# Attention scores with queries on the partitions and tokens along the rows, probabilities turned afterwards, and turned mLSTM queries on two column tiles

## The chip, the cores and the metric

The kernel runs on all 8 cores of one Trainium2 chip. Each core computes 64 of the 512 output tokens and shares nothing with the others but memory. The time is that of the slowest core, in microseconds on the device, as the median of several runs. TensorE (PE) multiplies, VectorE (DVE) and ScalarE (ACT) work elementwise, GpSimd (POOL) helps and issues gathers, SyncE (SP) issues most loads.

## The reference, cut to what matters

A decoder block in fp32. Four mLSTM heads and four retention heads share one input projection, and a product-key expert layer follows.

```
a = rmsnorm(meta tokens and x)
mq, mk, mv, mo, rq, rk, rv, rg, gates = split(a @ w_in)
# mLSTM, for query t and token s <= t (F: running sum of log_sigmoid(f), i: input gate)
S[t, s]  = (mq_t . mk_s) * d^-0.5 * exp(F_t - F_s + i_s - m_t)
h_m[t]   = sum_s S[t, s] mv_s / max(|sum_s S[t, s]|, exp(-m_t))
# retention
R[t, s]  = (rot(rq)_t . rot(rk)_s) * d^-0.5 * gamma_h^(t - s)
h_r[t]   = sum_s R[t, s] rv_s
y = concat(head_norm(sigmoid(mo) * h_m), silu(rg) * head_norm(h_r)) @ w_out
# per token and peer head: 16 of 16384 experts by product keys
out = rmsnorm(h + y + sum_k softmax(top)_k * gelu(u_k . x) * v_k)
```

## The kernel before, in words

A core has its 64 own queries (NQ) and up to 544 tokens (TOK = 32 + 4 x 128), all normed and turned once, so that the model dimension lies on the partitions: `xt_h` and `xt_l`, the high and low parts of fp32 in fp32r. A product of two fp32 operands at fp32r speed is three matmuls, high by high, high by low and low by high (`three`, whose inner line is L933; most of PE's rows carry that line and are told apart by their tiles).

The mLSTM keys are never formed. A head's queries are multiplied with its turned key weights ("turned queries", `qp`: 8 chunks of the model dimension by 4 heads x 64 queries), and then with the tokens. The values are not formed either: the probabilities weigh the normed token rows (`xn_h`, `xn_l`; `weighted_tokens`), and the result goes through the value weights (`head_values`). The retention keys are formed, 544 columns a head in two halves (`retention_keys`), rotated on DVE (`turn_keys`), and multiplied with the rotated queries (`retention_scores`).

Scores before the change have tokens on the partitions, in five tiles (32 and four times 128), and 256 columns of 4 heads x 64 queries. That is the form in which `weighted_tokens` wants the probabilities. Gate terms and floors are spread over the partitions by products of four-row operands (L1043), and the row sums for the denominators are a product with ones (`denominators`, L1078, L1081), turned by L1133.

Each engine's order is written out by hand, with semaphores between them. PE: own queries; gates; keys of head 0; turned queries (L1024); keys 1; gate terms (L1038, L1043); memory scores; keys 2; retention scores 0 and 1 (L1063); keys 3; scores 2; the output gates of the own tokens (`own_columns_times`, L954, on two column tiles: 64 stationary columns that write 64 partitions each); scores 3; weighted tokens of the mLSTM group; denominators; the first two chunks of the retention group; head values; the rest; output projection; expert queries; and at the end one product pair a gathered expert row (L1217). ACT makes high parts (L475 of the key blocks, L479 of the turned queries, L468 of the token rows, L521 of the probabilities) and the exponentials (L505, L506 in the gates' chain); DVE makes low parts (L709, L734, L766), the gates' chain (L684 to L702) and rotations (L723 to L725, L750 to L753); POOL makes the low parts of the four key blocks (L396) and then issues 64 gathers (L429). SP loads weight blocks in the order of their use through a ring of 8, each load waiting until its place is free. The gathers read 67 MB; the first needs the first expert's index, made on DVE from the expert queries.

## Time and profile before

| | |
|---|---|
| median of 3 runs | 371.4 us (365.37 to 372.69) |
| profiled execution | 362.76 us |
| its span on the slowest core (5) | 360.7 us |
| spans of cores 0 to 7 | 359.0, 357.5, 360.3, 359.0, 356.9, 360.7, 357.6, 360.1 us |
| busy: PE, weight loads, DVE, ACT, POOL | 262.7, 136.8, 185.3, 102.5, 80.4 us |
| DMA | 102 MB, 283 GB/s on the mean |

The span runs from the first to the last instruction of a core. Busy times are averages over stages with different limits and don't say what bounds a stage. The chain that ended last is followed back from the last instruction, at each step to what released it.

### The profile page before, as it was taken

The page shows a single profiled execution, that of the slowest core. Times are in us where ns is not written, and L with a number is a line of the kernel's source. Part 1 is how long each engine was busy: PE and PEld are TensorE (multiplying, and loading weights), DVE is VectorE, ACT ScalarE, POOL GpSimd, SP SyncE. Part 2 cuts the span into 40 slices and gives each one's busy share as a digit, 9 for nine tenths or more (in the row PEclk, how much of TensorE's full clock was granted, in tenths as well). Part 3 has the DMA queues.
Part 4 walks back from the last instruction along what each step waited for, and adds up shares of the span by engine and source line. Part 5 has one row for each costly group of instructions (what it writes and reads, how often), then busy time and mean ns, then how long its engine had stood idle before and what let it go on. Part 6 is the DMA issues. An engine that isn't in the chain of part 4 may idle for free.

```text
span 360.7 us, 3767 instructions; the slowest of 8 cores (356.9 to 360.7 us)
## 1 busy us (share of the span) xinstructions
PE 262.7 (73%) x1394; PEld 136.8 (38%) x1394; DVE 185.3 (51%) x420; ACT 102.5 (28%) x255; POOL 80.4 (22%) x78
## 2 busy tenths in 40 slices
PE   4969999999999998687656650855644566665663
PEld 1428999997799953353100000100001100000100
DVE  1753799653351111889543369644379344444442
ACT  4646602030311222325222232321124222222223
POOL 1002403020000000440823331633332533332000
PEclk9999998999999999989965566765555755555556
DMA  6999507712999997299999999999999999999981
GB/s 169 323 311 344 201 0 213 255 61 86 298 313 327 359 328 245 49 302 337 331 340 340 343 344 343 345 341 323 346 316 337 343 343 342 342 343 346 329 328 29
DMA packets 19469, 102.03 MB, mean 283 GB/s; under 512 B 2261, under 2 KB 2517, under 8 KB 11258
## 3 DMA queue, kind: packets, MB, share of 16 engines
q0 software_dynamic: 9216, 67.11, 54.5%
q1 hardware_dynamic: 10154, 34.54, 29.6%
q8 instruction: 11, 0.18, 0.2%
q10 hardware_dynamic: 80, 0.13, 0.1%
q14 instruction: 8, 0.07, 0.0%
HBM read 101.51 MB, written 0.26 MB: 282 GB/s over the span
## 4 chain that ended last, share of the span: by engine, by line
DMA 49%; PE 35%; DVE 6%; ACT 3%; POOL 3%; issue 2%; SPq 0%; POOLq 0%; DVEq 0%
DMA rows<-in_w_experts,eidx 43%; PE ps L933 18%; DMA raw<-in_w_blocks 4%; PE ps L1217 3%; DVE rows L896 3%; PE ps L954 2%; PE ps L1107 2%; PE ps L1148 2%; PE ps L1024 2%; POOL rows L429 2%; PE ps L1063 1%; DMA xf<-in_x_keys 1%; PE ps L1176 1%; PE ps L968 1%; ACT diag L605 1%
## 5 line engine op out<-in xcount | busy, mean ns | idle before, releaser
L1217 PE MATMUL ps<-rows,diag 128*64 128x512 f32 x256 | 109.3, 960 | 77.1 <-ACT diag L605 76.9
L896 DVE SCALAR_TENSOR_TENSOR rows<-rows,hg 128x1024 f32<-128x1024 f32 x64 | 77.8, 1226 | 87.6 <-DMA rows<-in_w_experts,eidx 87.5
L429 POOL DMA_INDIRECT rows<-in_w_experts,eidx x64 | 67.3, 1052 | 185.6 <-PE ps L1217 109.6
L1217 PEld LDWEIGHTS ps<-rows,diag 128*64 128x64 f32 x256 | 18.2, 189 | 168.2 <-ACT diag L605 166.0
L600 ACT ACTIVATE acts<-dots,rstd 128x1 f32<-128x1 f32 x64 | 18.9, 295 | 125.5 <-DVE rows L896 125.4
L605 ACT ACTIVATE diag<-gmask,acts 128x64 f32<-128x64 f32 x64 | 22.3, 349 | 2.1
L396 POOL TENSOR_TENSOR wk_l<-raw,wk_h 128x1024 fp32r<-128x1024 f32 x4 | 10.4, 2590 | 48.7 <-ACT wk_h L475 48.7
L954 PE MATMUL ps<-raw,xq 128*64 128x512 f32 x64 | 17.2, 663 | 3.4 <-DMA raw<-in_w_blocks 3.4
L933 PE MATMUL ps<-xt_h,wk_h 128*128 128x272 f32 x64 | 18.7, 292 | 0.2
L933 PE MATMUL ps<-xt_h,wk_l 128*128 128x272 f32 x64 | 18.5, 288 | 0.0
L933 PE MATMUL ps<-xt_l,wk_h 128*128 128x272 f32 x64 | 18.4, 288 | 0.0
L933 PEld LDWEIGHTS ps<-xt_h,wk_h 128*128 128x128 f32 x64 | 12.1, 188 | 0.6 <-POOL wk_l L396 0.3
L933 PEld LDWEIGHTS ps<-xt_l,wk_h 128*128 128x128 f32 x64 | 12.0, 188 | 0.0
L933 PEld LDWEIGHTS ps<-xt_h,wk_l 128*128 128x128 f32 x64 | 12.0, 188 | 0.0
L933 PE MATMUL ps<-qp_h,xt_h 128*128 128x256 f32 (+1 forms) x40 | 12.0, 301 | 0.0
L933 PE MATMUL ps<-qp_l,xt_h 128*128 128x256 f32 (+1 forms) x40 | 12.0, 299 | 0.0
L933 PE MATMUL ps<-qp_h,xt_l 128*128 128x256 f32 (+1 forms) x40 | 11.9, 297 | 0.0
L654 DVE SCALAR_TENSOR_TENSOR xf<-xf,rstd,ps 128x1024 f32<-128x1024 f32 (+2 forms) x6 | 6.5, 1100 | 10.1 <-ACT rstd L460 10.1
L723 DVE TENSOR_TENSOR kshift<-ps,rope 64x544 f32<-64x544 f32 x8 | 5.8, 722 | 7.6 <-PE ps L933 4.3
L933 PE MATMUL ps<-pm_h,xn_h 128*128 128x256 f32 x32 | 9.1, 283 | 0.0
L933 PE MATMUL ps<-pr_h,xn_h 128*128 128x256 f32 x32 | 9.1, 283 | 0.0
L933 PE MATMUL ps<-pm_l,xn_h 128*128 128x256 f32 x32 | 9.0, 283 | 0.0
(211 smaller groups left out, 404.3 us busy)
## 6 DMA issues: line engine op xcount, KB each, us to landing
raw<-in_w_blocks SPq DMA_DIRECT2D x32, 512.0 KB, 14.1
wv<-in_w_blocks SPq DMA_DIRECT2D x16, 512.0 KB, 9.8
pq<-in_w_blocks SPq DMA_DIRECT2D x8, 512.0 KB, 10.4
xf<-in_x_keys SPq DMA_DIRECT2D x4, 512.0 KB, 8.7
rows<-in_w_experts,eidx POOLq DMA_INDIRECT x64, 23.2
ret<-in_ret SPq DMA_DIRECT2D x1, 640.0 KB, 4.8
rope<-in_rope SPq DMA_DIRECT2D x1, 544.0 KB, 15.1
wg<-in_w_gates SPq DMA_DIRECT2D x1, 256.0 KB, 13.0
```

Of the source, the lines that this page charges most:

```text
L396: nc.gpsimd.tensor_tensor(wk_l[:, h % 2, :], raw[:, ring_use(B_KR[h]) % RING, :], wk_h[:, h % 2, :].bitcast(F32), ALU.subtract).then_inc(k ...
L429: nc.gpsimd.indirect_dma_start(out=rows[:, n % GRING, :, :].rearrange("p a d -> p (a d)"), out_offset=None, in_=w_experts, in_offset=bass. ...
L600: link(nc.scalar.activation(acts[:, i, k:k + 1], dots[:, i, k:k + 1], ACT.Gelu, scale=norm2))
L605: nc.scalar.mul(diag[:, n % DRING, :], gmask[:, i % 2, k, :], acts[:, i, k:k + 1]).then_inc(diag_ready, 1)
L654: nc.vector.scalar_tensor_tensor(xf[0:r, t, cols], xf[0:r, t, cols], rstd[0:r, t:t + 1], gain1[0:r, cols], ALU.mult, ALU.mult).then_inc(do ...
L896: nc.vector.scalar_tensor_tensor(rows[:, n % GRING, 0, :], rows[:, n % GRING, 0, :], 1.0, hg[:, :], ALU.mult, ALU.mult, accum_out=dots[:, ...
L933: ins = nc.tensor.matmul(out_ap, s_, m_, start=first and i == 0, stop=last and i == 2)
L954: ins = nc.tensor.matmul(column_tile(bank, half), xq[:, k, :], w[:, half * 512:(half + 1) * 512], start=k == 0, stop=k == KD - 1)
L1024: ins = nc.tensor.matmul(ps[:, QP_BANK + k // 2, at:at + NQ], turned[h][:, k * P:(k + 1) * P], qT[:, 0, h * NQ:(h + 1) * NQ], start=True, ...
L1107: ins = nc.tensor.matmul(column_tile(V_BANK[g], odd)[:, pair(j)], paT[:, g, k, h * NQ:(h + 1) * NQ], w[h][:, k * P:(k + 1) * P], start=k = ...
L1148: ins = nc.tensor.matmul(column_tile(0, half), y[:, h, :], w[:, half * 512:(half + 1) * 512], start=False, stop=h == NH - 1)
L1217: ins = nc.tensor.matmul(column_tile(6, half), diag[:, n % DRING, :], rows[:, n % GRING, 1, half * 512:(half + 1) * 512], start=False, sto ...
```

## The change

The memory scores now have queries on the partitions: for each pair of heads (`j`) 128 rows, 2 x 64 queries, and 544 tokens along the row in two banks of 272 columns. The gates' token term is spread by a four-row product into banks of the same form (`spread_gates`), and enters ACT's exponential together with a per-partition bias (`own_col`); the causal mask is a product with a constant (`past`) on the last 64 tokens; one DVE instruction a pair multiplies scores and weights and sums the row. The retention scores take the same form, on two column tiles. Both sets of probabilities are then turned by ten PE transposes each (`turn_probs`), and split into high and low from PSUM. The product with ones and what belonged to it go. The turned queries are computed with the queries stationary (64 columns) and 512 columns of key weights moving, on two column tiles, copied by ACT (`query_part`) and turned back by 16 transposes, between the halves of the second head's keys.

Moved: on ACT the high token rows 0 to 2 go ahead of the own queries' copy, and the cast of the second key block (`split_high(1)`) goes ahead of the wait for the gates and their Exp; on DVE the low token rows go ahead of the gates' chain; POOL's mask and cast of ones go, so the third and fourth key blocks don't wait for them; SP's load of the decay table no longer waits for L1043, since the table has a place of its own; the first expert queries' load waits for the first group of weighted tokens alone.

The diff's core (removed bodies that stand in the code above are cut, and twelve columns of indentation):

```diff
@@ constants, SP and POOL @@
+S_BANK = [4, 6]
+U_BANK = [0, 2]
+OWN_AT = 288
+R_BANK = [4, 0]
+TURN_BANK = 6
+TURN_SMALL = 4
-PX_BANKS = [[0, 1, 2, 3], [4, 5, 7, 3]]
-O_BANK = 6
+PX_BANKS = [[2, 3, 0, 1], [5, 7, 6, 4]]
+O_BANK = 5
 V_BANK = [2, 1]
-Y_BANK = 6
+Y_BANK = 3
-sp.wait_ge(bc_done, 1)
...
-sp.wait_ge(den_done, 1)
-sp.wait_ge(pr_lo, 2)
+sp.wait_ge(pa_done, KD // 2)
...
-pool.wait_ge(const_loaded, 32)
-nc.gpsimd.tensor_copy(ones_r[:, :], consts[:, C_ONE:C_ONE + P]).then_inc(ones_ready, 1)
-pool.wait_ge(d_exp, 2)
-last = prob[:, KT - 1, :]
-nc.gpsimd.affine_select(out=per_head(last), in_=per_head(last), compare_op=ALU.is_ge, fill=0.0, base=OWN0,
-                        pattern=[[0, MH], [1, NQ]], channel_multiplier=-1).then_inc(d_mask, 1)
@@ ACT @@
+for n in range(3):
+    high_rows(n)
 act.wait_ge(w_used, KD)
 nc.scalar.copy(q_rows, ps[:, 4, :]).then_inc(q_rows_ready, 1)
 split_high(0)
-high_rows(0)
+high_rows(3)
+high_rows(4)
 act.wait_ge(q_tr, 1)
 nc.scalar.copy(qT[:, :, :].rearrange("p g (h q) -> p h g q", q=NQ), ps[:, 5, :].rearrange("p (h g q) -> p h g q", g=2, q=NQ)).then_inc(q_ready, 1)
-for n in range(1, KT):
-    high_rows(n)
+split_high(1)
 act.wait_ge(g_an, 1)
 link(nc.scalar.activation(g_rows[:, 2, :], g_rows[:, 2, :], ACT.Exp))
 nc.scalar.activation(g_rows[:, 2, :], g_rows[:, 2, :], ACT.Ln, bias=1.0).then_inc(g_ln, 1)
-split_high(1)
+for b in range(4):
+    act.wait_ge(qr_done, b + 1)
+    nc.scalar.copy(query_part[b], ps[:, QP_BANK + b, :]).then_inc(qr_ready, 1)
 for b in range(4):
     high_qp(b)
...
-def high_probs(dst, ready, done):
-    act.wait_ge(ready, 1)
-    nc.scalar.copy(dst[:, BIG, :], prob[:, BIG, :]).then_inc(done, 1)
-    act.wait_ge(ready, 2)
+split_high(2)
+def decay(j):
+    act.wait_ge(u_done, j + 1)
+    if j == 0:
+        act.wait_ge(xn_split, KT)
+    nc.scalar.activation(halves(prob[:, j, :]), both(U_BANK[j]), ACT.Exp, bias=own_col[:, j:j + 1]).then_inc(d_exp, 1)
+act.wait_ge(u_done, 1)
+link(nc.scalar.copy(own_col[:, 0:2], ps[:, 1, OWN_AT:OWN_AT + 2]))
+nc.scalar.activation(own_col[:, 2:4], ps[:, 1, OWN_AT + 2:OWN_AT + 4], ACT.Exp, scale=-1.0).then_inc(floor_ready, 1)
+decay(0)
+decay(1)
+def high_probs(dst, turned, done):
+    act.wait_ge(turned, 1)
+    nc.scalar.copy(dst[:, BIG, :], turned_big).then_inc(done, 1)
     for part in (THIRD_ROWS, FIRST_ROWS):
-        ins = nc.scalar.copy(dst[part, 0, :], prob[FIRST_ROWS, 0, :])
...
-split_high(2)
-high_probs(pm_h, p_ready, p_hi)
 split_high(3)
+high_probs(pm_h, p_turned, p_hi)
 act.wait_ge(w_used, blocks_used(B_V - 1))
 nc.scalar.activation(og[:, :, :].rearrange("p g n -> p (g n)"), ps[:, O_BANK, :], ACT.Exp, scale=-1.0)
 nc.scalar.copy(tmp[:, 1, :], ps[:, O_BANK, HQ:2 * HQ]).then_inc(o_ready, 1)
-high_probs(pr_h, pr_ready, pr_hi)
-for b in range(KD // 2):
-    read_weighted(0, b)
-act.wait_ge(den_done, 1)
-nc.scalar.activation(hden[:, :], ps[:, 0, 0:HQ], ACT.Abs).then_inc(den_read, 1)
+read_weighted(0, 0)
+read_weighted(0, 1)
+high_probs(pr_h, pr_turned, pr_hi)
+read_weighted(0, 2)
+read_weighted(0, 3)
 read_weighted(1, 0)
 head_rstd(0)
 read_weighted(1, 1)
-read_heads(0)
 read_weighted(1, 2)
 read_weighted(1, 3)
+read_heads(0)
 head_rstd(1)
@@ DVE @@
+for n, t in enumerate(NORM_OF):
+    r = ROWS[t]
+    dve.wait_ge(xn_hi, n + 1)
+    low_rows = xn_h[THIRD_ROWS, t, :] if t == 0 else xn_l[:, t, :]
+    nc.vector.tensor_tensor(low_rows, xf[0:r, t, :], xn_h[0:r, t, :].bitcast(F32), ALU.subtract).then_inc(xn_split, 1)
...
...
+past = consts[:, C_PAST:C_PAST + NQ]
+def weigh_memory(j):
+    dve.wait_ge(d_exp, j + 1)
+    link(nc.vector.tensor_tensor(prob[:, j, OWN], prob[:, j, OWN], past, ALU.mult))
+    dve.wait_ge(s_done, j + 1)
+    nc.vector.scalar_tensor_tensor(halves(prob[:, j, :]), both(S_BANK[j]), SCALE, halves(prob[:, j, :]), ALU.mult, ALU.mult,
+                                   accum_out=hsum[:, j:j + 1]).then_inc(p_ready, 1)
+def weigh_retention(j):
+    dve.wait_ge(sr_done, j + 1)
+    nc.vector.scalar_tensor_tensor(halves(ret[:, j, :]), both(R_BANK[j]), SCALE, halves(ret[:, j, :]), ALU.mult, ALU.mult).then_inc(pr_ready, 1)
...
-dve.wait_ge(s_done, KT)
-dve.wait_ge(d_exp, 2)
-dve.wait_ge(d_mask, 1)
-weigh_scores(prob, p_ready)
+weigh_memory(0)
+weigh_memory(1)
+dve.wait_ge(table_loaded, 48)
+weigh_retention(0)
+turn_keys(2)
+dve.wait_ge(floor_ready, 1)
+dve.wait_ge(p_ready, 2)
+link(nc.vector.scalar_tensor_tensor(hden[:, :], hsum[:, :], -1.0, hsum[:, :], ALU.mult, ALU.max))
+link(nc.vector.tensor_tensor(hden[:, :], hden[:, :], own_col[:, 2:4], ALU.max))
+link(nc.vector.reciprocal(rden[:, :], hden[:, :]))
 low_probs(pm_h, pm_l, p_hi, p_lo)
-for h in range(2, RH):
-    turn_keys(h)
-dve.wait_ge(table_loaded, 48)
-dve.wait_ge(sr_done, RH)
-dve.wait_ge(p_lo, 2)
-weigh_scores(ret, pr_ready)
-low_probs(pr_h, pr_l, pr_hi, pr_lo)
+turn_keys(3)
+weigh_retention(1)
...
-dve.wait_ge(den_read, 1)
-nc.vector.tensor_tensor(hden[:, :], hden[:, :], floor_bc[:, :], ALU.max).then_inc(den_ready, 1)
-dve.wait_ge(den_turned, 1)
-link(nc.vector.reciprocal(rden[:, :], ps[:, 0, HQ:HQ + 2]))
+low_probs(pr_h, pr_l, pr_hi, pr_lo)
@@ PE @@
+for j in range(2):
+    for half in range(2):
+        for odd in range(2):
+            h = 2 * j + odd
+            ins = nc.tensor.matmul(column_tile(QP_BANK + 2 * j + half, odd), qT[:, 0, h * NQ:(h + 1) * NQ], turned[h][:, half * 512:(half + 1) * 512],
+                                   start=True, stop=True)
+        ins.then_inc(qr_done, 1)
+retention_keys(1, range(0, 1))
+pe.wait_ge(qr_done, 4)
+pe.sem_inc(w_used, MH)
+pe.wait_ge(qr_ready, 4)
 for k in range(KD):
-    for h in range(MH):
-        at = (k % 2) * HQ + h * NQ
-        ins = nc.tensor.matmul(ps[:, QP_BANK + k // 2, at:at + NQ], turned[h][:, k * P:(k + 1) * P], qT[:, 0, h * NQ:(h + 1) * NQ],
-                               start=True, stop=True)
+    for j in range(2):
+        at = (k % 2) * HQ + j * P
+        part, in_part = query_part[2 * j + k // 4], slice(k % 4 * P, (k % 4 + 1) * P)
+        ins = nc.tensor.transpose(ps[:, QP_BANK + k // 2, at:at + P], part[:, in_part], ident[:, :])
     if k % 2 == 1:
         ins.then_inc(qp_done, 1)
-pe.wait_ge(qp_done, KD // 2)
-pe.sem_inc(w_used, MH)
-retention_keys(1)
-pe.wait_ge(g_u, 1)
+retention_keys(1, range(1, 2))
+def memory_scores(j):
+    for c in range(2):
+        cols = slice(c * KHALF, (c + 1) * KHALF)
+        for k in range(KD):
+            ins = three(ps[:, S_BANK[j] + c, 0:KHALF], (qp_h[:, k, pair(j)], qp_l[:, k, pair(j)]), (xt_h[:, k, cols], xt_l[:, k, cols]),
+                        k == 0, k == KD - 1)
+    ins.then_inc(s_done, 1)
+def spread_gates(j):
+    pe.wait_ge(k_turned, j + 1)
+    if j == 0:
+        pe.wait_ge(g_u, 1)
+        for odd in range(2):
+            part = slice(odd * NQ, (odd + 1) * NQ)
+            for n in range(2):
+                at = OWN_AT + 2 * n
+                nc.tensor.matmul(ps[part, 1, at:at + 2], own_rows[:, n, :], ident[0:MH, odd:MH:2], start=True, stop=True)
+    at = TOK + 2 * j * P + NQ
+    for c in range(2):
+        ins = nc.tensor.matmul(ps[:, U_BANK[j] + c, 0:KHALF], gconst[:, at:at + P], g_rows[:, 0, c * KHALF:(c + 1) * KHALF], start=True, stop=True)
+    ins.then_inc(u_done, 1)
+def retention_scores(j):
+    if j == 0:
+        pe.wait_ge(rot_ready, 1)
+        pe.wait_ge(p_ready, 1)
+    else:
+        pe.wait_ge(k_turned, RH)
+    for c in range(2):
+        for odd in range(2):
+            h = 2 * j + odd
+            ins = nc.tensor.matmul(ps[odd * NQ:(odd + 1) * NQ, R_BANK[j] + c, 0:KHALF], qrot[:, h * NQ:(h + 1) * NQ],
+                                   krot[:, odd, c * KHALF:(c + 1) * KHALF], start=True, stop=True)
+    ins.then_inc(sr_done, 1)
+def turn_probs(rows_of, turned_done):
+    for t in range(KT):
+        for j in range(2):
+            out_ap = turned_small[:, pair(j)] if t == 0 else turned_big[:, t - 1, pair(j)]
+            ins = nc.tensor.transpose(out_ap, rows_of[:, j, tile_cols(t)], ident[:, :])
+    ins.then_inc(turned_done, 1)
 pe.wait_ge(const_loaded, 32)
 pe.wait_ge(qp_lo, 4)
...
+memory_scores(0)
+spread_gates(0)
+memory_scores(1)
+spread_gates(1)
+retention_scores(0)
 retention_keys(2)
-retention_scores(0)
+retention_keys(3)
+pe.wait_ge(p_ready, 2)
+pe.wait_ge(pr_ready, 1)
+turn_probs(prob, p_turned)
+own_columns_times(B_O, O_BANK, range(KD))
 retention_scores(1)
-retention_keys(3)
-retention_scores(2)
-own_columns_times(B_O, O_BANK, range(KD))
-retention_scores(3)
...
-weighted_tokens(0, pm_h, pm_l, range(KD))
-pe.wait_ge(ones_ready, 1)
-pe.wait_ge(pa_ready, 1)
-denominators()
+weighted_tokens(0, pm_h, pm_l, range(KD // 2))
+pe.wait_ge(pr_ready, 2)
+turn_probs(ret, pr_turned)
+weighted_tokens(0, pm_h, pm_l, range(KD // 2, KD))
 pe.wait_ge(pr_lo, 2)
 weighted_tokens(1, pr_h, pr_l, range(2))
-pe.wait_ge(den_ready, 1)
-for j in range(2):
-    ins = nc.tensor.matmul(ps[:, 0, HQ + j:HQ + j + 1], hden[0:1, pair(j)], consts[0:1, C_ONE:C_ONE + 1], start=True, stop=True)
-ins.then_inc(den_turned, 1)
```

## Rows read from the trace of the kernel before

**Rows 1.** Page, the span in 40 equal slices: granted clock and DMA share.
```profile
PEclk9999998999999999989965566765555755555556
DMA  6999507712999997299999999999999999999981
```

**Rows 2.** The chain that ended last, in order of time: start, length, what.
```profile
39.14 7.11 PE ps L1024 x64
...
46.38 6.27 PE ps L933 x48
...
53.01 1.84 PE ps L1043 x16
54.84 21.86 PE ps L933 x168
76.71 2.53 PE ps L1063 x20
...
86.58 7.02 PE ps L954 x32
...
107.68 1.14 PE ps L1081 x8
...
111.94 0.53 PE ps L1133 x4
```

**Rows 3.** First gather on GpSimd (cores 5 and 6), and spans with mean clock.
```profile
147.64 1.11 POOL L429 DMA_INDIRECT rows<-in_w_experts,eidx x1 [70.17 <-DVE eidx L851]
144.51 1.11 POOL L429 DMA_INDIRECT rows<-in_w_experts,eidx x1 [70.16 <-DVE eidx L851]
...
core 5: 360.7 us, clock 0.776
core 6: 357.6 us, clock 0.769
```

**Rows 4.** The chain on core 0: four transposes of 128 x 128.
```profile
30.90 0.44 PE ps L1014 x4
```

**Rows 5.** DMA issues around 25 us: the second key block's, with its time to landing.
```profile
25.06 0.33 SPq L329 DMA_DIRECT2D raw<-in_w_blocks x1
...
raw<-in_w_blocks SPq DMA_DIRECT2D x1, 512.0 KB, 14.0
```

**Rows 6.** Timeline of ScalarE, core 5: start, length, line, operation, out<-in, idle before.
```profile
38.27 0.65 ACT L505 ACTIVATE g_rows<-g_rows 4x544 f32<-4x544 f32 x1
...
39.51 1.03 ACT L475 CAST wk_h<-raw 128x1024 fp32r<-128x1024 f32 x1
```

**Rows 7.** Timeline of VectorE, core 5.
```profile
39.71 0.71 DVE L695 SCALAR_TENSOR_TENSOR g_rows<-g_rows 4x544 f32<-4x544 f32 x1 [2.20 <-ACT g_rows L506]
...
47.72 2.49 DVE L709 TENSOR_TENSOR qp_l<-ps,qp_h 128x512 fp32r<-128x512 f32 x4
...
58.05 1.46 DVE L723 TENSOR_TENSOR kshift<-ps,rope 64x544 f32<-64x544 f32 x2
...
61.04 2.93 DVE L750 TENSOR_TENSOR tmp<-qT,rope 64x256 f32<-64x256 f32 x2
```

**Rows 8.** The key blocks' low halves on GpSimd to 60 us: shortest, median, longest, starts.
```profile
L396 POOL TENSOR_TENSOR wk_l<-raw,wk_h x2: 2393/2578/2762, 30.4 to 40.6; 128x1024 fp32r<-128x1024 f32 x2
```

**Rows 9.** Busy times in a stretch: PE, weight loads, DVE, ACT, POOL, granted clock, DMA.
```profile
57.00:59.30 2.30, 2.30 (x13) 2.30 (x13) 2.25 (x6) 1.25 (x2) 0.00 (x0) 0.50 0.90 320
```

**Rows 10.** Timeline of TensorE: products of few rows with 512 moving columns.
```profile
2.48 3.75 PE L974 MATMUL ps<-gain_row,one_row 1*128 1x512 f32 x4 [2.48 <-DMA gain_row<-in_gain]
...
145.39 1.13 PE L1201 MATMUL ps<-h_gained,consts 64*128 64x512 f32 x4
```

**Rows 11.** The chain, directly behind the first head values' column tiles.
```profile
116.11 0.32 PE ps L1092
```

**Rows 12.** Core 3: a piece of its chain, and its cast of the second key block.
```profile
52.01 1.84 PE ps L1043 x16
...
38.85 1.03 ACT L475 CAST wk_h<-raw 128x1024 fp32r<-128x1024 f32 x1
```

131 lines of the change are left out of this document (38 added, 93 removed).

## The prediction

> **What bounds the kernel now.** I read the page's slices first [rows 1]: from the eighteenth slice on, 153 us, the DMA digits stand at 9 while the clock granted to TensorE (PE) soon falls; ahead of that the clock is nearly always full and the DMA has pauses. So there are two stages with different limits. The chain that ended last names them [rows 2]: from 39 us to the gathers almost every piece is PE, one directly behind the other; then come the expert gathers by DMA. The change lies between 39 and 126 us, so PE instructions taken out there are worth their time, unless another engine becomes late. Does a gain there reach the end? Compare two cores [rows 3]: core 5 begins its first gather at 147.64 and spans 360.7 us, core 6 at 144.51 and 357.6. 3.13 us of start are 3.1 us of end; the gather stage keeps its length, and a saving passes through one for one. The profiled execution took 362.76 us, 2.06 more than its span and 8.64 below the median of 371.4 of the three runs; I take the microseconds off the median unscaled.
>
> **Turned queries.** Now 64 instructions (each fp32 product is two in the trace) take 7.11 us, 0.111 each [rows 2]: 128 stationary columns and only 64 moving ones. New are eight products of 64 stationary and 512 moving columns on two column tiles, 16 instructions. The output gates already run in that form: 32 in 7.02 us, 0.219 each, so 16 take 3.5. Then 16 transposes turn the result back; four now take 0.44 us [rows 4], so 1.8. Net 7.1 - 5.3 = 1.8 us less. ScalarE (ACT) must copy four banks between, half as wide as a key block and so some 0.6 us each, under the first half of the second head's keys (3.1 of 6.27 us): hidden.
>
> **What becomes late before the scores.** The change also moves ACT's cast of the second key block ahead of the gates' Exp. That block is issued at 25.06 and takes 14.0 to land [rows 5]: 39.06. Now ACT starts Exp at 38.27 and casts at 39.51, when the block is there [rows 6]. Afterwards it waits for 39.06, casts for 1.03, and Exp starts at 40.1, 1.8 later. VectorE (DVE) hangs on that: its gate rows start at 39.71 behind the logarithm, and behind them the low halves of the turned queries end at 47.72 + 2.49 = 50.2 [rows 7]; afterwards at 52.0. PE alone would come to the scores at 39.14 + 3.5 + 6.27 + 1.8 = 50.7. GpSimd (POOL) adds to that: its low half of the first key block took 2.39 us beside an idle DVE, the second 2.76 beside a busy one [rows 8], and DVE's low token rows now move beside the first: up to 0.4, 51.1. So PE waits about 0.9 us for DVE, and the scores begin at 52.05 instead of 54.84. The 2.8 us gained hold the removal of the four-row products that now stand there (1.84, and 0.35 of transposes ahead of them [rows 2]). The second block's low half is ready at 40.1 + 2.8 = 42.9, as PE finishes the queries at 42.6 to 43.0: no further wait. Of the moved token rows DVE does three in its idle time before the gates; the gates' first part may slip 1.4 us, within what ACT waits for the block anyway.
>
> **From the scores to the end of the weighted tokens.** Terms, all on PE:
> - Memory scores: of the chain's 168 instructions in 21.86 us, 120 are the scores and 48 a head's keys (6.27 the piece before), so 15.6. New: 96 products of 272 columns, twice those 48, 12.5. Saved 3.1. Of this 1.5 is clock: core 5 was at the lower level (granted 0.50, 1.2 of 2.4 GHz) from 57 to 59.3 us, with 13 matmuls in 2.3 us [rows 9] where 15.6 - 1.5 over 120, 0.118 each, gives 19; such a dip, some 3 us long, stands right behind the 2.2 us of four-row work.
> - Retention scores: now 40 instructions, 20 of them 2.53 [rows 2], 5.1 in all. New: 16 on column tiles with 272 moving columns, 0.219 x 272/512 = 0.116 each, 1.9. Saved 3.2.
> - Spreading the gates: eight small instructions at 0.06, as short as half of a four-row one's 0.115 (twice the stationary columns), 0.5; and four four-row products of 272 columns, eight instructions. Their nearest rows lie far apart: 1 x 512 took 3.75 for four, 0.47 for 272 columns, and 64 x 512 1.06 for four, 0.14 [rows 10]. I take 0.23, twice the price on column tiles, where two halves can run at once: 1.8. Added 2.3, between 1.6 and 4.3.
> - Denominators: eight products in 1.14, one more of 0.3, and the turn of 0.53 go [rows 2]; the row sums come out of DVE's product. Saved 2.0. The maximum and reciprocal left on DVE are done long before the head values.
> - Turning the probabilities: ten transposes twice, 0.11 each, less for the two of 32 columns. Added 2.1.
> - Going into and out of column tiles some six times more: the stacked product behind the head values takes 0.32 in the chain [rows 11] and 0.12 elsewhere. That includes a drain that is there anyway; I add 0.5 for six, with 1.2 as the bound.
>
> Sum: -3.1 - 3.2 + 2.3 - 2.0 + 2.1 + 0.5 = -3.4, and with the 2.8 ahead of it 6.2 us off core 5, of which 1.5 is the dip.
>
> **The covers.** The decay exponentials and products lie beside PE's keys of 6.1 to 6.3 us a head. DVE after the scores' start: keys turned 61.04 - 58.05 = 3.0, queries rotated 2.93 and two small ones of 0.4, keys turned again 3.0 [rows 7], free at 62. PE needs the first product only at 52.05 + 6.3 + 1.4 + 6.3 + 0.9 = 67: 4 us to spare, of which a mask and a product take 1. Thinner is this one: the turned probabilities pass an ACT cast as wide as a key block's (1.03) and a DVE subtraction (twice the 0.6 of a query bank), with three small ones of some 0.4, and a turn of keys (3.0) must follow before the second retention scores: 6.5 us under the output gates' 7.02 on PE. What it lacks is on the path. The second set has 6.2 us of weighted tokens over some 3.5. SyncE (SP) no longer waits for the four-row products with the table and the output gates' blocks; they land earlier, where the DMA's sixth slice stands at 0 [rows 1]. Later loads are released by events that all move with PE.
>
> **Which core ends last.** Core 3 had no dip and spans 359.0 us. Its scores begin at 52.01 + 1.84 = 53.85; afterwards, with the second key block there by the 38.85 at which its ACT casts [rows 12], 13.0 behind that as on core 5, at 51.85. It gains 2.0 + 3.4 - 1.5 = 3.9: 355.1. With no dip anywhere the slowest of eight so gives 360.7 - 355.1 = 5.6 us; a dip on a late core takes 1.5 back, 4.1. The four-row products stay, in stretches of 1.4 and 0.9 us instead of 2.2, so dips should be fewer, yet one is likely on some core: I take 4.4. 371.4 - 4.4 = 367.0, and 358.4 for a profiled execution.
>
> **Two rules of the Trainium skill.** On the cost of changing tiles, "TensorEngine Tiling (Array Packing)", Key Properties, says that a change of tiling mode drains the engine. By that the whole 0.32 of rows 11 would be paid at each change, six times 1.9 instead of 0.5, and the forecast would be 368.4; the row shows 0.2 over the usual 0.12. On the clock, "TensorE: Matmul & The Clock Gate", Part 4, says that transposes don't count as busy for the clock gate, which speaks against this change. That is rival 3, worked out from rows.
>
> **Rivals.**
> 1. The forecast, 367.0: chance 0.50.
> 2. Faster by over 2%: no dip (5.6), the wide four-row products at 0.14 instead of 0.23 (0.7 more), the second key block a microsecond earlier so that PE never waits (0.9 more): 7.2, 364.2, with its upper half past 2%. For it: a shorter thin stretch ahead of the scores. Against: all three are needed. 0.20.
> 3. Each of three new stretches of transposes (1.8, 1.1, 1.1 us) brings a dip of 1.5 us to a late core: 4.5 against 5.6, so 1.1 is left, 370.3. For it: the dip behind thin work in rows 9. Against: the first tokens' transposes lie in the second slice, at a full clock [rows 1]. 0.12.
> 4. Slower: ACT now stands in front of the second key block with the gates' Exp queued behind it, and DVE's gate rows and PE's scores behind that. Each microsecond that the block lands later is one on the path; from 39.06 + 4.4 = 43.5 the change loses, and at 44.5 the time is 372.4. For it: nothing else shields the gates. Against: 14.0 us to land would have to be 18.4. 0.08.
> 5. The gather stage takes the gain back, since eight cores share the memory: 371.4. Against: rows 3. 0.10.
>
> **How the numbers follow.** About 2% is what a measurement of this kernel can tell from no change. The range goes from 2 us below rival 2, for the spread of the three runs, to just under rival 4: 362.0 to 372.0; the gates' spreading at its dearest (2.0 more) and the tiles at theirs (0.7) stay inside. Faster by over 2%: half of rival 2, and 0.13 for terms of the forecast that are all too dear by a little, 0.23. Slower by over 2%: 0.06, for rival 4 at its far end and a broken cover. The rest, 0.71, lies within.
>
> **What would show it.** The profile after should have the turned queries in 3.5 us and 16 transposes in 1.8; ACT waiting for the second key block, and PE for DVE's low halves, just before the scores; scores of 12.5 us, retention scores of 0.9 each; no wait of PE at the second of these; the first gather 4 to 6 us earlier. I would be wrong if the cover under the output gates breaks, if the wide four-row products cost 0.47 each, or if the length from first gather to end changes.

## The result and the profile after

The changed kernel takes 361.03 us as the median of its runs, against 366.43 of the kernel before beside it: ratio 0.986 (95% interval 0.983 to 0.989), 4 to 6 us faster. The forecast was 367.0, in a range of 362.0 to 372.0: a gain of 1.2% came as 1.4%, but the forecast was counted from 371.4, and the measured time lies 1.0 below the range. In some executions of any kernel here the cores of one die run at a lower clock and the time is some per cent longer; by their length two of the three times known ahead (371.4 and 372.7) were such, the ratios leave them out, and stretches of a trace are read on the other cores.

The page's slices of the profiled execution (361.03 us), granted clock and DMA share, beside [rows 1]:

```profile
PEclk9989999999999999789755555955556655555555
DMA  7999964015999994699999999999999999999961
```

The 8 of the seventh slice, where the dip stood before, is gone; on this core the third slice has one, and from the fourth to the sixteenth all are 9. The new hole in the DMA at the seventh to ninth slice goes with the loads that no longer wait: the table is issued at 35.5 us instead of 54.9, and has landed.

The chain that ended last, now core 1's, in two stretches (start, length, what). It answers [rows 2, 4]:

```profile
42.07 3.65 PE ps L1031 x16
45.73 3.23 PE ps L937 x24
48.96 1.75 PE ps L1043 x16
...
59.76 0.33 PE ps L1066 x8
60.09 1.11 PE ps L1069 x4
61.20 6.23 PE ps L937 x48
67.44 1.11 PE ps L1069 x4
68.55 1.07 PE ps L1081 x8
69.61 12.28 PE ps L937 x96
81.90 1.09 PE ps L1090 x10
...
82.99 7.02 PE ps L958 x32
...
90.01 0.92 PE ps L1081 x8
```

L1031 are the turned queries, L1043 their turn back, L1066 and L1069 the gates' spreading, L1081 the retention scores (L1063 before), L1090 the turned probabilities, L958 the output gates (L954 before). Forecast against measured: 3.5 and 3.65; 1.8 and 1.75; scores 12.5 and twice 6.23; spreading 2.3 and 2.55; retention 1.9 and 1.99; turning 2.1 and 2.18. Between 82.99 + 7.02 and 90.01 nothing is missing: the thin cover held.

First gathers of cores 5 and 1, then the spans [rows 3]:

```profile
139.98 1.09 POOL L438 DMA_INDIRECT rows<-in_w_experts,eidx  x1 [70.27 <-DVE eidx L855]
142.99 1.09 POOL L438 DMA_INDIRECT rows<-in_w_experts,eidx  x1 [70.26 <-DVE eidx L855]
```

```profile
core 1: 359.1 us, clock 0.754
...
core 5: 355.9 us, clock 0.756
```

I cut the span in three, for all eight cores. Up to the start of the scores: 53.7 us on the mean before, 51.3 after. From there to the first gather: 91.4 before, 92.9 on the four cores with a dip of the clock; 89.4 to 89.5 after, on all eight, so 1.9 less, or 3.4 with the dip that is gone. From the gather to the end: 213.1 in the profile before, 216.0 in this one, a loss of 2.9; before_again, below, speaks for the chip as its cause.

What stands ahead of the scores, on core 1: DVE, then ACT, then POOL, which answer [rows 6 to 8, 12]:

```profile
33.65 3.68 DVE L694 TENSOR_TENSOR xn_l<-xf,xn_h 128x1024 fp32r<-128x1024 f32 x2 [0.85 <-ACT xn_h L477]
37.36 2.00 DVE L705 TENSOR_SCALAR g_rows<-ps,gb 4x272 f32<-4x272 f32 x4
...
41.22 0.71 DVE L712 SCALAR_TENSOR_TENSOR g_rows<-g_rows 4x544 f32<-4x544 f32 x1
```

```profile
40.09 1.05 ACT L484 CAST wk_h<-raw 128x1024 fp32r<-128x1024 f32 x1 [5.05 <-DMA raw<-in_w_blocks]
41.96 0.66 ACT L516 ACTIVATE g_rows<-g_rows 4x544 f32<-4x544 f32 x1 [0.82 <-DVE g_rows L712]
```

```profile
32.75 2.36 POOL L412 TENSOR_TENSOR wk_l<-raw,wk_h 128x1024 fp32r<-128x1024 f32 x1 [30.88 <-ACT wk_h L484]
41.22 2.94 POOL L412 TENSOR_TENSOR wk_l<-raw,wk_h 128x1024 fp32r<-128x1024 f32 x1 [6.11 <-ACT wk_h L484]
```

ACT waits for the second key block, as forecast. But the moved low token rows (L694) end only at 37.33, and DVE's gates (L705) begin behind them: 30.9 to 32.4 on the cores before, 33.9 to 37.4 now. A part of that slip is a hold. In the kernel before the rows stood where POOL was idle, and three took 3.50 (core 5):

```profile
52.61 3.50 DVE L734 TENSOR_TENSOR xn_l<-xf,xn_h 128x1024 fp32r<-128x1024 f32 x3
```

Now two take 3.68, begun while POOL worked on its first block (32.75 to 35.11). On all eight cores one of the moved rows takes 2.54 to 2.60 us instead of 1.21. The product L712, which lets PE write the turned queries over the gates' banks, ends at 41.93, and PE's 16 wait for it until 42.07 (0.4 to 0.6 us of wait on each core). On core 5, whose tokens came earlier, the scores begin at 50.49, on this one at 53.56.

One more pair, core 5: the first running maximum or sum (SCAN) on DVE, before and after, each with POOL's key block beside it (before 40.62 for 2.76 us, after 39.67 for 2.35):

```profile
41.20 3.32 DVE L697 TENSOR_TENSOR_SCAN g_rows<-g_rows 4x544 f32<-4x544 f32 x1
```

```profile
40.94 1.66 DVE L716 SCALAR_TENSOR_TENSOR g_rows<-g_rows 4x544 f32<-4x544 f32 x1 [1.88 <-ACT g_rows L517]
...
43.38 1.28 DVE L718 TENSOR_TENSOR_SCAN g_rows<-g_rows 4x544 f32<-4x544 f32 x1
```

Before, the scan began while POOL was at work (40.62 to 43.38) and took 3.32 instead of 1.28. After, the product ahead of it was held, to 42.60, by 0.95 (1.66 against 0.71). From Exp to the last low half of the queries the chain took 11.94 before and 10.84 after.

### The profile page after: what moved, and what is told of

It reads as the page before. It is cut to its first block, busy times and chain, and to the rows that moved or that the text cites. A ratio compares the mean times of both kernels' runs of the same rounds, so it can differ in the third digit from the quotient of the medians.

```text
span 359.1 us, 3606 instructions; the slowest of 8 cores (353.9 to 359.1 us)
## 1 busy us (share of the span) xinstructions
PE 259.3 (72%) x1316; PEld 128.0 (36%) x1316; DVE 180.8 (50%) x412; ACT 103.4 (29%) x258; POOL 78.4 (22%) x76
## 4 chain that ended last, share of the span: by engine, by line
DMA 49%; PE 32%; DVE 8%; ACT 4%; issue 3%; POOL 2%; SPq 1%; POOLq 0%; DVEq 0%
DMA rows<-in_w_experts,eidx 44%; PE ps L937 15%; DMA raw<-in_w_blocks 5%; PE ps L1237 4%; DVE rows L900 3%; PE ps L958 3%; PE ps L1131 2%; PE ps L1168 2%; POOL rows L438 2%; ACT xn_h L477 1%; PE ps L1196 1%; PE ps L1031 1%; ACT diag L621 1%; SPq L350 1%; PE ps L1116 1%
## 5 line engine op out<-in xcount | busy, mean ns | idle before, releaser
L1237 PE MATMUL ps<-rows,diag 128*64 128x512 f32 x256 | 110.5, 967 | 77.3 <-ACT diag L621 76.8
L958 PE MATMUL ps<-raw,xq 128*64 128x512 f32 x64 | 17.9, 692 | 3.3 <-DMA raw<-in_w_blocks 3.3
L546 ACT COPY paT<-ps 128x512 f32<-128x512 f32 x8 | 4.7, 587 | 18.5 <-PE ps L937 18.5
L1196 PE MATMUL ps<-wv,xt 128*64 128x256 f32 x64 | 9.6, 467 | 0.0
L937 PE MATMUL ps<-xt_h,qp_h 128*128 128x272 f32 x32 | 9.3, 291 | 0.0
L937 PE MATMUL ps<-xt_h,qp_l 128*128 128x272 f32 x32 | 9.3, 289 | 0.0
L937 PE MATMUL ps<-xt_l,qp_h 128*128 128x272 f32 x32 | 9.2, 288 | 0.0
```

Source lines behind the costliest of these rows:

```text
L937: ins = nc.tensor.matmul(out_ap, s_, m_, start=first and i == 0, stop=last and i == 2)
L958: ins = nc.tensor.matmul(column_tile(bank, half), xq[:, k, :], w[:, half * 512:(half + 1) * 512], start=k == 0, stop=k == KD - 1)
L1196: ins = nc.tensor.matmul(column_tile(4 + i % 2, second)[:, 0:2 * P], xt2[:, 2 * part + k // 2, k % 2, :], w[second][:, 2 * k * P:2 * (k + ...
L1237: ins = nc.tensor.matmul(column_tile(6, half), diag[:, n % DRING, :], rows[:, n % GRING, 1, half * 512:(half + 1) * 512], start=False, sto ...
```

## The experiments

The first four shared one chip and the kernel before (366.24). "Scores at" is the mean over the cores of the time at which PE begins the memory scores.

**after_again**: the changed kernel once more.

> The changed kernel as it is. In the two profiled executions the first gather moved from 145.8 to 140.8 us on the mean of the cores (5.0 earlier), but the length from there to the end grew from 213.1 to 216.0. Theory A: that length wanders from one execution to the next, and the gain is the 5.0 us of the front; then the ratio is again 0.986 (5 us of 366), and the length in this profile lies somewhere between 213 and 216. Theory B: a start of all gathers that is earlier makes the gather stage longer; then the length is again 216, and the profiled span again 2 us above what the front alone gives.

360.33 us, ratio 0.982 (0.974 to 0.990). Scores at 51.1 on the mean, 89.4 to 89.6 to the gather, 215.6 to the end. Neither theory is excluded by that; before_again decides what the length hangs on.

**old_row_order**: ACT's and DVE's row work put back where it was.

```diff
 ACT: high rows 0 / rest behind the own queries' copies; split_high(1) behind Ln
 DVE:
-for n, t in enumerate(NORM_OF): low token rows   # ahead of the gates
 for b in range(4): low_qp(b)
+for n, t in enumerate(NORM_OF): low token rows
+dve.wait_ge(xn_split, KT)
 turn_keys(0)
```

> The changed kernel with the token rows' high and low parts, and the cast of the second key block, back in their old places on ScalarE and VectorE. Theory A (the moved rows are a price before the scores but a cover behind them): the gates start 3 us earlier on VectorE (31 instead of 34 us) and TensorE no longer waits for them at the turned queries, but the five low rows (5.9 us) now stand ahead of the key rotation (3.0) that the spreading of the gates waits for, which has 6.3 us of scores to hide under: TensorE waits 2.6 us there, and the whole is 1 to 3 us slower than the changed kernel (ratio to the kernel before 0.990 to 0.995). Theory B (moving the rows only costs): nothing new is late, the scores start 0.5 to 2 us earlier and the ratio is 0.981 to 0.985.

366.79, ratio 1.002 (0.999 to 1.004): the whole gain gone, where theory A had 1 to 3 us. The scores began at 51.0, no later than with the change, but from there to the gather it took 94.9 to 96.3 instead of 89.5. Core 5: DVE, POOL, PE's wait, the clock:

```profile
50.99 3.30 DVE L745 TENSOR_TENSOR xn_h<-xf,xn_h 32x1024 fp32r<-32x1024 f32 x1
54.32 3.50 DVE L745 TENSOR_TENSOR xn_l<-xf,xn_h 128x1024 fp32r<-128x1024 f32 x3
```

```profile
49.80 3.41 POOL L412 TENSOR_TENSOR wk_l<-raw,wk_h 128x1024 fp32r<-128x1024 f32 x1 [6.89 <-ACT wk_h L484]
```

```profile
PE ps L1065 <- DVE krot L736: 3.8, 1, 3.8
```

```profile
61.00:64.00 3.00, 3.00 (x18) 2.34 (x18) 2.89 (x6) 0.95 (x3) 0.00 (x0) 0.67 0.00 0
```

The last row is a stretch with PE, weight loads, DVE, ACT and POOL busy, granted clock and DMA. A row (L745) held by POOL, the rows ahead of the first rotated keys, PE waiting 3.8 us for those (banks of the gates' spreading), and behind the wait a clock of 0.67. The wait was expected at 2.6; the held row and the lower clock were not in the expectation. So the move of the rows pays not ahead of the scores, where I had looked, but behind them.

**pool_cast_back**: POOL's cast of ones put back behind the second key block.

```diff
 split_low(1)
+nc.gpsimd.tensor_copy(ones_r[:, :], consts[:, C_ONE:C_ONE + P])
 split_low(2)
```

> The changed kernel with GpSimd's cast of the ones (128 columns, its output used by nobody) back behind the second key block's low half. In the kernel before, VectorE's first scan of 4 x 544 took 3.32 us while GpSimd worked, against 1.28 in the changed kernel. Theory A (VectorE stands still while GpSimd has the memory port, so the removed cast is a gain that was not in the sum): the cast of 1.3 us makes VectorE's gate chain 1 to 1.3 us longer, the scores start about 1 us later, and the time is 1 us more than that of the changed kernel. Theory B (the long scan had another cause): VectorE's chain and the time stay as they are.

360.21, ratio 0.981 (0.975 to 0.987), DVE's durations beside it unchanged and the scores at 51.3. That cast wasn't what stretched the scan: theory A fell, and the key block's subtraction was left.

**old_queries**: the turned queries in the old form, the rest changed.

```diff
-four times two products of 64 x 512, ACT's copies, 16 transposes
+for k in range(KD): for h in range(MH): 128 x 64 products into ps[:, QP_BANK + k // 2, ...]
```

> The changed kernel with the turned queries as before: 32 products of 64 moving columns, with no column tiles, no copies by ScalarE and no 16 transposes. Theory A (TensorE sets the start of the scores): 7.1 us stand instead of 3.65 + 1.75, so the scores start 1.7 us later and the time is 1.7 us more (ratio to the kernel before 0.990 to 0.992). Theory B (VectorE's chain behind the gates sets it, as forecast): of the 1.7 us only 0.8 or less shows, since the low halves are there no sooner.

363.04, ratio 0.990 (0.986 to 0.993), scores at 53.2, 2.0 later. Against the 0.982 of after_again that is 2.8 us in time, though the intervals overlap; the forecast's 1.8 for this part lies within them. The start agrees with theory A: TensorE sets it, and not, as forecast, DVE's chain.

The next four ran on a second chip and have no ratio; they are read by stretches of their traces.

**scores_twice**: the second pair's scores computed twice.

```diff
+for again in range(2 if j == 1 else 1):
     for k in range(KD):
```

> The changed kernel with each product of the second pair's memory scores computed twice (48 more products, the same result): 6.2 us more on TensorE between the scores and the gathers. Theory A (the gather stage keeps its length, and a microsecond ahead of it is one of the whole): first gathers 6.2 us later, length from there to the end 215.6 as now, time 366.5. Theory B (a later start is given back in part, as the gathers of eight cores share the memory): the length shrinks by 1 to 3 us and the time is 363.5 to 365.5.

95.4 to 95.6 from scores to gather on six cores instead of 89.5, and 213.3 to 215.4 from gather to end. 6.1 us of PE's work are 6.1 at the gather, and the gather stage keeps its length.

**thin_products**: eight four-row products, as the change removes them, put back ahead of the scores.

```diff
+for n in range(2):
+    for h in range(MH):
+        nc.tensor.matmul(ps[:, 7, 304:304 + NQ], gconst[:, ...], own_rows[:, n, :], start=True, stop=True)
 memory_scores(0)
```

> The changed kernel with the eight four-row products of 64 columns that stood ahead of the scores in the kernel before (16 instructions, 1.84 us) put back there, their output used by nobody. Theory A (thin work brings the lower clock level): about half of the cores show a granted clock under 1.00 in the 4 us behind it and lose 1.5 us more, so the first gathers come 1.9 us later on some cores and 3.4 on others, and the time is 3 us more than the changed kernel's 360.3. Theory B (the dips of the kernel before had another cause): no core dips, and all lose 1.9.

The products take 1.92 us on PE ahead of the scores, and on three of the six cores read 91.0 from the scores to the gather, on the others 89.5. Core 3's clock behind them:

```profile
54.00:56.00 2.00, 2.00 (x11) 2.00 (x10) 1.94 (x4) 0.00 (x0) 0.00 (x0) 0.50 0.61 238
```

So the thin products can bring the dip of 1.5 us that [rows 9] showed; on half of the cores they didn't.

**rows_between**: the token rows between the gates' first part and the logarithm; **rows_between_rope_late**: this, and the rotation table's load behind the weight blocks. The first of the two expectations calls the second run "the run above".

```diff
 ACT: high rows 0 ahead of the own queries, 1 to 4 behind their last copy
+ACT: split_high(1) between Exp and Ln
+DVE: low token rows ahead of dve.wait_ge(g_ln, 1)
```

> Only the order of the token rows of the run above, with the loads as in the changed kernel. If the second key block's landing (some 38.8 us) is what sets the scores' start on an ordinary core (12 us behind it), they still start at 50.8 there, and only a core with late tokens gains, 1.5 to 2 us; the time is 0.5 to 1.5 us less than the changed kernel's. If the gates' chain sets it, every core gains 1 us or more.

> The changed kernel with three steps reordered: ScalarE makes only the first high token rows ahead of the own queries and the other four behind the queries' last copy; VectorE makes the low rows between the gates' first part and the wait for ScalarE's logarithm, in time in which it idles; and the rotation table is loaded behind the key blocks, so that the second key block lands some 1.8 us earlier. Theory A (behind the gates and the second key block TensorE still waits): the gates start at 31 instead of 34 us, the turned queries 0.7 us earlier on an ordinary core and 3 us on one whose tokens came late, the scores at 49.7 instead of 51.1 on the mean; the time is 1.5 to 2.5 us less than the changed kernel's 360.3. Theory B (that stretch is bound elsewhere): within 0.5 us of it.

Both expected earlier scores, and neither theory came. They began at 53.2 to 55.5 on seven cores with rows_between and at 54.5 to 57.2 with both. On core 5 of rows_between three rows took 5.66 us instead of 3.50, with POOL's second block begun among them, and a scaling of 4x64 elements (`own_rows`), 0.18 elsewhere, took 2.16 beside POOL's third. So about 4 us are DVE held by POOL; another 3 are the rows themselves, which on that core kept the gates' chain waiting from 39.99, when the logarithm was ready, to 44.94.

The next four shared a third chip (before: 363.68).

**before_again**: the kernel before, once more.

> The kernel before, unchanged, profiled on the chip of this job, so that the stretches of before and after can be compared on one chip. Theory A (the stretch from the first gather to the end belongs to the chip): that stretch has, within 1 us, the same mean here as in the three other kernels of this job, whether it is 213 or 216. Theory B (before's shorter 213.1 belongs to the kernel before, and the change lengthens the gather stage): it is 2 us or more shorter than in the others. Start of the scores at 53.2 to 54.2 on the mean of the cores and 91.4 us from there to the first gather, 92.9 on cores with a dip of the clock.

Gather to end 213.8 on the mean, beside 214.1 to 214.2 in each of the next three: theory A, the change doesn't lengthen the stage. On the first chip it was 215.5 to 215.9 in all four kernels, the old row order among them. So the 2.9 us that the profile after seems to lose most likely lie in the chip. Which chips the first two profiles ran on isn't recorded, but none of the seven times of the kernel before in the comparison was under 365.16, and its profile took 362.76, as on this chip (362.6 to 364.2). Five of its cores had the dip (92.7 to 92.9, against 91.4).

**rope_late**: the rotation table's load behind the weight blocks.

```diff
-sp.dma_start(rope[:, :, :], rope_in).then_inc(rope_loaded, 16)
 for b in range(B_KR_LAST, B_O + 1):
     load_block(b)
+sp.dma_start(rope[:, :, :], rope_in).then_inc(rope_loaded, 16)
```

> The changed kernel with the load of the rotation table moved behind the weight blocks, so that the second key block is issued some 1.8 us earlier. Theory A (the second key block's landing, through ScalarE that waits for it with the gates' Exp behind it, sets the start of the scores): its cast starts 1.0 to 1.8 us earlier and the scores begin as much earlier on cores where ScalarE waited for it, up to the 0.9 us that TensorE alone allows; the time is 0.5 to 1.0 us below the changed kernel. Theory B (the landing doesn't decide, since the gates' first part on VectorE is only ready when the block has landed): scores within 0.3 us of the changed kernel's.

359.27, ratio 0.989 (0.987 to 0.991). Neither theory came as written. The scores are at 51.6 on the mean, no earlier than in the changed kernel (51.1 to 51.3), so the earlier landing doesn't pay by itself. The cast starts 1.9 to 3.4 us earlier than in after_again, but the scores begin at 49.6 to 50.4 on cores 1, 2 and 5, and at 51.3 to 53.3 on the others. The row that parts them, with POOL's block beside it, cores 1 and 3:

```profile
37.31 0.71 DVE L712 SCALAR_TENSOR_TENSOR g_rows<-g_rows 4x544 f32<-4x544 f32 x1
```

```profile
37.49 2.76 POOL L412 TENSOR_TENSOR wk_l<-raw,wk_h 128x1024 fp32r<-128x1024 f32 x1 [6.29 <-ACT wk_h L484]
```

```profile
37.56 2.46 DVE L712 SCALAR_TENSOR_TENSOR g_rows<-g_rows 4x544 f32<-4x544 f32 x1
```

```profile
37.11 2.35 POOL L412 TENSOR_TENSOR wk_l<-raw,wk_h 128x1024 fp32r<-128x1024 f32 x1 [5.65 <-ACT wk_h L484]
```

Whoever starts first has nearly its usual time, and the other stands until it ends. On the three cores DVE was ahead by 0.10 to 0.18 us, and POOL took 2.76 to 2.83; on the five POOL was ahead, and DVE took 2.2 to 2.8. PE waited 2.1 to 2.7 us on these five, and on two of them, 0 and 3, its 16 turned queries took 5.35 instead of 3.65 behind it.

**rows_split**: the rows spread, three of them to places behind the gates.

```diff
 ACT: high_rows(0), high_rows(1), q_rows, split_high(0), qT, high_rows(2..4), split_high(1)
 DVE:
-all five low token rows ahead of the gates
+two ahead of the gates
 for b in range(4): low_qp(b)
+one here
 turn_keys(0)
+two here
```

> The changed kernel with the token rows' halves spread: ScalarE makes two rows' high parts ahead of the own queries' copy and three behind it; VectorE makes two low parts ahead of the gates, one behind the turned queries' low parts and two behind the first rotated keys, where GpSimd works on no key block. Theory A (late low token rows delay the gates and so TensorE's turned queries and the scores): gates start 1.5 to 3 us earlier (31.5 to 33), the scores 0.5 to 1.0 us earlier, rotated keys of the second head still ready in time (no wait of TensorE at the gates' spreading), time 0.5 to 1.0 us below the changed kernel: a version ahead of both. Theory B (the two engines' collisions on VectorE decide, not the order): the scores begin no earlier than in the changed kernel, or TensorE waits for the rotated keys and the clock dips, 1 to 3 us slower.

357.69, ratio 0.985 (0.982 to 0.987). Gates at 31.0 to 32.3, scores at 50.3 on the mean, 89.5 to the gather: no wait at the rotated keys. Theory A for the starts; on this chip it is 1.6 us ahead of rope_late, and the changed kernel itself didn't run here.

**rows_split_rope_late**: both edits.

> Both edits together. Theory A: the gates' first part is ready by 37.5 and the second key block has landed by then, so neither holds the other; the scores begin 1.0 to 1.7 us earlier than in the changed kernel and the time is 1.0 to 1.7 us below its. Theory B (only one of the two is late at a time and something else, VectorE held by GpSimd during the scan, comes next): no more than 0.3 us better than the better of the two alone.

357.03, ratio 0.983 (0.979 to 0.986). Scores at 49.2, the latest core at 49.7, instead of 51.3 and 53.6 in the changed kernel, and 1.0 ahead of the better of the two edits alone: theory A. It is 1.7% below the kernel before.

The last four ran on a fourth chip (before: 364.32).

**after_third**: the changed kernel a third time.

> The changed kernel, unchanged, in more rounds beside the kernel before and beside the best version, on one chip. Theory A (the mechanisms were right and only the base, the median of three runs, was off): the time is 5.0 to 5.6 us below that of the kernel before on the same chip, ratio 0.984 to 0.987, wherever that lies. Theory B (the change brings more than 5.6 us in some executions, from something not in the sum): ratio below 0.983.

360.75, ratio 0.985 (0.981 to 0.989): theory A's size, though the interval reaches into theory B. The comparable times spread from 357.1 to 361.6, and the profile is of the longest of them. Its slowest core, 1, shows where such a spread can come from; DVE, POOL, and the chain:

```profile
39.72 2.68 DVE L712 SCALAR_TENSOR_TENSOR g_rows<-g_rows 4x544 f32<-4x544 f32 x1
```

```profile
39.48 2.35 POOL L412 TENSOR_TENSOR wk_l<-raw,wk_h 128x1024 fp32r<-128x1024 f32 x1 [5.86 <-ACT wk_h L484]
```

```profile
42.55 5.35 PE ps L1031 x16
47.90 3.22 PE ps L937 x24
```

POOL was 0.24 us ahead. The scores began at 55.71, on the others at 50.0 to 52.3.

**memset_first**: rope_late, with DVE's fill of ones ahead of that product.

```diff
+link(nc.vector.memset(one, 1.0))
 nc.vector.scalar_tensor_tensor(gt, gf, -1.0, gf, ALU.mult, ALU.min).then_inc(g_an, 1)
-link(nc.vector.memset(one, 1.0))
```

> The changed kernel with the later rotation table, and on VectorE the fill with ones put ahead of the gates' last product, which so starts 0.55 us later. With the later table alone, that product started within 0.2 us ahead of GpSimd's low half of the second key block on three cores and took 0.71 us, and behind its start on five cores and took 2.2 to 2.8. Theory A (a VectorE product with both operands in SBUF that starts while GpSimd works on a key block stands until GpSimd ends): it now starts behind GpSimd's on all eight cores, ends within 0.7 us of GpSimd's end, 2 us or more after its start on every core, and the scores of cores 1, 2 and 5 begin 2 to 4 us later than with the later table alone (51.5 or later); the time is 0 to 1 us above it, as the slowest cores were held already. Theory B (the five cores' product was slow for another reason of theirs): it takes 0.71 on three cores again, and the scores there begin 0.5 us later.

360.25, ratio 0.989 (0.986 to 0.992). On seven cores the product now began behind POOL's start and took 1.30 to 2.07 us, ending 0.57 to 0.59 behind POOL on each of them (shorter than the 2 I had set, since it began later in POOL's 2.35); on core 3, late for another reason, POOL was done and it took 0.71. Cores 1, 2 and 5 began their scores at 53.6 to 53.8, 3.2 to 4.2 later than with rope_late on the third chip. Theory A. Core 1, where the same product took 0.71 in rope_late, DVE and POOL:

```profile
38.78 1.74 DVE L713 SCALAR_TENSOR_TENSOR g_rows<-g_rows 4x544 f32<-4x544 f32 x1
```

```profile
37.59 2.35 POOL L412 TENSOR_TENSOR wk_l<-raw,wk_h 128x1024 fp32r<-128x1024 f32 x1 [5.59 <-ACT wk_h L484]
```

**pool_after_gates**: rope_late, with POOL waiting for the product.

```diff
 split_low(0)
+pool.wait_ge(g_an, 1)
 split_low(1)
```

> The changed kernel with the later rotation table, where GpSimd waits for the gates' last product on VectorE before it begins the low half of the second key block. Theory A (the collision in front of the turned queries is what keeps the earlier block from paying): the product takes 0.71 us on all eight cores, TensorE's turned queries start 38.0 to 39.5 (core 6 perhaps 40) instead of up to 41.6, no dip in them (3.65 us for the 16), the scores begin at 49.7 to 51.5 on all cores, mean 50.3 against 51.6 with the later table alone and 51.2 in the changed kernel, and the time is 1.5 to 3 us below the later table alone. Theory B (the wait only moves the loss to the second half of the second head's keys, for which the low half now comes late): TensorE waits there for GpSimd and the scores begin no earlier.

0.71 on all eight cores, no dip in the turned queries (3.65), and 11.5 us from their start to the scores on every core, where six cores of memset_first needed 12.9 to 13.2. Scores at 51.0 on the mean, where 50.3 was expected; cores 0 and 1, whose gates began only at 36, at 52.3 and 52.6, the others at 50.1 to 50.9. The hold is gone; the late tokens of two cores are not. Two comparable times (358.43 and 357.07) are too few for a ratio.

**best_again**: rows_split_rope_late once more.

> The version with the spread token rows and the later rotation table once more, in more rounds, beside the changed kernel on the same chip. Expected: scores 1.7 to 2.2 us earlier than in the changed kernel, time 1.5 to 2.2 us below it (ratio to the kernel before 0.978 to 0.982) and a smaller spread of the cores' starts, since no core meets VectorE's collision with GpSimd in front of the turned queries. If it is within 0.7 us of the changed kernel, the gain of the first comparison was the chip's.

Scores at 49.5 on the mean against 51.3 of after_third, latest core 50.6 against 55.7. Its lowest time was 356.40, against 357.07, and there is no ratio here. So it is shown that this order begins the scores some 1.8 us earlier; that it beats the changed kernel in time is not: 0.983 on one chip stands beside 0.986, 0.982 and 0.985 on others, with intervals that overlap.

## Why the prediction missed

**The step that failed** is "I take the microseconds off the median unscaled": the 4.4 us taken off stand beside 5.1 measured (4 to 6), but the median of 371.4 was 5.0 above the 366.43 of the comparison. 366.43 - 4.4 = 362.0 would have stood beside 361.03. The range gave "the spread of the three runs" 2 us, and they spread over 7.3. The profiled execution gave the warning: at 362.76 it lay 8.64 below the median, and 358.4 was forecast for one of after (361.03 came, with the 2.9 of the gather stage in it). The lowest of the three times, 365.37, lay within 1.1 us of the later median. A base between that time and the profile would have kept the result in the range. The 4.4 is in part luck, as two of its terms missed in opposite ways (the clock, and the start of the turned queries, both below).

**From the scores to the gather: right.** -3.4 with the dip, -1.9 without; both measured. Each term was within 0.3 us but the last. Going into and out of column tiles, for which I had set 0.5, is left with 0.1: the terms as measured sum to -3.14 - 3.11 + 2.55 - 2.0 + 2.18 = -3.52 (the denominators as in the working), against -3.4 from scores to gather. In the spreading the working takes 0.47 and 0.14 as bounds, where [rows 10], 3.75 and 1.13 for four, give 0.50 and 0.15; 0.28 was measured, for the 0.23 chosen. By the rule in the Trainium skill's "TensorEngine Tiling (Array Packing)", Key Properties, each change pays a drain; the trace agrees that there is a price (L1116 behind the retention scores takes 0.32 again, 0.12 elsewhere), but the 368.4 that paying it in full six times gave isn't borne out.

**The clock: mis-sized.** I kept one likely dip (5.6 - 1.5 = 4.1, taken as 4.4). None came: on all eight cores the granted clock was 1.00 from 28 to 76 us. By the forecast's own terms that is 5.6; 5.1 came, as something was lost ahead of the scores. Rival 3 fell. Core 1's transposes:

```profile
48.90:50.80 1.90, 1.90 (x20) 1.90 (x18) 1.76 (x5) 1.37 (x3) 0.00 (x0) 1.00 0.86 239
82.00:83.20 1.20, 1.20 (x12) 0.95 (x11) 0.00 (x0) 0.17 (x1) 0.00 (x0) 1.00 0.07 14
```

The Trainium skill's "TensorE: Matmul & The Clock Gate", Part 4, says that transposes don't count as busy; if so, it cost nothing in these stretches of 1.75 and 1.09 us, while four-row products of 1.92 us brought a dip on three of six cores (thin_products).

**Ahead of the scores: right sum, wrong reasons.** 2.8 less was forecast for a core, 2.3 measured on the mean. But the chain I wrote down wasn't the one that ran. From the start of the turned queries to the scores PE needed 11.8 us on the mean instead of 15.8, 4.0 less and not 2.8; but the turned queries themselves began at 39.6 instead of 37.9, behind the late gates, and this 1.7 I had put at nothing. I had DVE's low halves as last, at 52.0, with scores at 52.05. On core 5 they ended at 50.34 and the scores began at 50.49: the block landed 0.5 earlier than 39.06 (on the mean ACT's cast began at 39.07, as forecast), and the DVE chain was 1.1 shorter, as the scan no longer began beside POOL. PE waited there at most 0.4 us, not 0.9. I had priced POOL and DVE side by side at "up to 0.4", from the 2.39 and 2.76 of [rows 8]; those are POOL's side of it. The price is on DVE's side, 0.6 to 2.2 us for each instruction that is held (1.3 to 1.4 for one moved row on every core), and [rows 7] had it: the 2.93 of two 64-partition products, begun beside POOL's third block (60.44, 2.82 long), is 0.85 where POOL is idle. Worst off were cores 1 and 2, whose tokens came late: there the moved rows, costed at nothing ("within what ACT waits for the block anyway"), delayed the gates to 37.4 and 36.4 and the scores to 53.6 and 52.6. This took back a good part on the slowest core.

By the rule in the Trainium skill's "SBUF — State Buffer", Who interferes with whom, a DVE instruction with two SBUF inputs and a GpSimd instruction that reads SBUF exclude each other, and "Issue order, not op shape, decides who blocks." The traces agree, with 0.1 us of order deciding over 1.5 us and more; and the subtractions with one operand in PSUM agree too: on core 5 four take 2.48 beside POOL's third block (from 49.06) and took 2.49 before, with POOL idle.

**The rest.** Rival 2 is nearest to what came in its first term (no dip). Rival 4: the block didn't land late, and rope_late shows that its landing alone didn't set the start. Rival 5 is refuted by before_again and scores_twice. No cover broke behind the scores' start.

## What to carry to other kernels

Set a forecast on a base that the profiled execution supports, and when the median of a few runs lies far above it, put that distance in the range. Before costing DVE work as hidden, lay POOL's rows beside it: in these traces a product of two SBUF operands that began while POOL subtracted a key block stood until POOL ended. And take moved work at the core whose inputs come last, for the slowest core sets the time.

## What the runs showed of the hardware

- A 0.71 us product of DVE became 2.2 to 2.8, decided by 0.1 us of order, and the scores came up to 3.7 us later (cores 1 and 3 of rope_late), 1.7 of it by PE's clock behind its own wait.
- That dip isn't certain: it came on two of the five waiting cores of rope_late and on six of seven of memset_first, after waits of 1.9 to 2.7 us without a visible difference (core 4 waited 2.7 and had none, core 0 waited 2.1 and had one).
- Held by POOL as well: the first scan (3.32 instead of 1.28, core 5 of the kernel before), a token row of 128x1024 (3.38 instead of 1.21, rows_between), and a scaling of 4x64 elements with a single input (2.16 instead of 0.18, rows_between).
- The stretch from first gather to end had a mean of 215.5 to 215.9 us on one chip and 213.0 to 214.2 on three others, whatever kernel ran.
